# Output-gate products between the states and numerators, the inverse transform between the values' products, turned heads between projection products

## The edit

- The sixteen quarters of the inverse transform move from between the numerators to between the value products of the last two tiles. `gate_rows(0, ...)` moves ahead of these. VectorE's `hyena_out` moves ahead of the states.
- The 32 steps of the output-gate products are dealt out: one behind each state, one behind most numerators. Banks are assigned by fixed lists, and ScalarE's `output_gate` calls are split up.
- The projection's Hyena half runs its first output half for three tiles, then the second, with a turned head ahead of each; `hsum` gets a slot of its own, since `w_out`'s second half is loaded later, when the output-gate products are done.
- One expert load is issued ahead of that load; two more filling products are run while VectorE picks the experts' tokens.

The loop over the loads in SyncE's list only moved below `expert_tile` and is left out, as is unchanged context.

```diff
@@ -172,7 +172,7 @@
...
         usp = slot(2, 0, 2048).rearrange("p (w j n) -> p w j n", w=2, j=2)
-        hsum = slot(4, 0, 2048).rearrange("p (c n) -> p c n", c=NLT)
+        hsum = slot(2, 0, 2048).rearrange("p (c n) -> p c n", c=NLT)
         x0t = slot(4, 2048, 4096).rearrange("p (i t) -> p i t", i=NCH)
@@ -334,18 +334,17 @@
...
         N_VEC1, N_VEC2 = 8, 7
-        hy_bank, qk_bank, kc_bank, v_bank, o_bank, usp_bank = {}, {}, {}, {}, {}, {}
+        hy_bank, qk_bank, kc_bank, v_bank, usp_bank = {}, {}, {}, {}, {}
         ksp_bank, htl_bank, htc_bank = {}, {}, {}
...
         def mb_bank(h, d):
-            return (3 if h < 2 else 2) + d
-
-        def score_bank(h):
-            return h if h < 2 else 0
-
-        INV_BANK = [1, 1, 1, 2]
+            return (4 if h < 2 else 2) + d
+
+        SCORE_BANK = [2, 3, 1, 1]
+        INV_BANK = [0, 1, 0, 1]
+        O_BANK = [6, 7, 0, 0]
         usq = moe[:, 3072:3584].rearrange("p (c n) -> p c n", n=DV)
@@ -448,10 +430,27 @@
...
+                if LOADS[n][0:2] == ("o", 1):
+                    sp.wait_ge(S["p_inv"], NCH)
+                    expert_tile(1, 0)
...
             sp.wait_ge(S["p_w"], done_count("i", 5))
             expert_tile(0, 0)
-            sp.wait_ge(S["p_inv"], NCH)
-            expert_tile(1, 0)
             sp.wait_ge(S["p_num"], 16)
@@ -815,15 +814,38 @@
...
 
+            def inverse(m):
+
+                i, c = divmod(m, NLT)
+                b = INV_BANK[i]
+                if c == 0:
+                    take(b)
+                t = slice(RESIDUES[c] * P, (RESIDUES[c] + 1) * P)
+                for wv in range(2):
+                    x = mm(B[b][:, t], folded(c, wv)[:, i * P:(i + 1) * P], idft[:, wv, c, :], start=(wv == 0), stop=(wv == 1))
+                if c == NLT - 1:
+                    x.then_inc(S["p_inv"], 1)
+                    users[b] = (S["v_inv"], i + 1)
+
             w = weights("i", 4).rearrange("p (k n) -> p k n", k=KD)
+            done_quarters = 0
             for t in range(NTT):
+                if t == NLT:
+                    gate_rows(0, 0, 0)
                 b = next_bank()
...
                     x = mm(B[b][:, :], ht[:, k, t * P:(t + 1) * P], w[:, k, :], start=(k == 0), stop=(k == KD - 1))
-                x.then_inc(S["p_v"] if t < NTT - 1 else S["p_w"], 1)
+                    if k == KD - 1:
+                        x.then_inc(S["p_v"] if t < NTT - 1 else S["p_w"], 1)
+                    if (t, k) == (NLT, 4):
+                        pe.wait_ge(d_inv, 16)
+                        pe.wait_ge(S["v_cx"], 1)
+                    n = 0 if (t, k) < (NLT, 4) else 1 if t == NLT else 1 + k % 2
+                    for _ in range(n):
+                        inverse(done_quarters)
+                        done_quarters += 1
                 v_bank[t] = b
                 users[b] = (S["a_v"], t + 1)
-            gate_rows(0, 0, 0)
 
@@ -862,22 +884,30 @@
...
 
-            states(0, 2 * (NTT - 1))
-
-            rotation[:] = [6, 7, 5]
-            w = weights("i", 5).rearrange("p (k n) -> p k n", k=KD)
-            for c in range(NLT):
-                b = next_bank()
-                for k in range(KD):
-                    x = mm(B[b][:, :], ht[:, k, LC + c * P:LC + (c + 1) * P], w[:, k, :], start=(k == 0), stop=(k == KD - 1))
-                x.then_inc(S["p_o"] if c < NLT - 1 else S["p_w"], 1)
-                o_bank[c] = b
-                users[b] = (S["a_o"], c + 1)
-                if c == 0:
-                    pe.wait_ge(S["v_mt"], 1)
-                    prepare(0)
-                if c == 2:
+            wo_in = weights("i", 5).rearrange("p (k n) -> p k n", k=KD)
+
+            def gate_products(n0, n1):
+
+                for n in range(n0, n1):
+                    c, k = divmod(n, KD)
+                    if k == 0:
+                        take(O_BANK[c])
+                    x = mm(B[O_BANK[c]][:, :], ht[:, k, LC + c * P:LC + (c + 1) * P], wo_in[:, k, :],
+                           start=(k == 0), stop=(k == KD - 1))
+                    if k == KD - 1:
+                        x.then_inc(S["p_o"] if c < NLT - 1 else S["p_w"], 1)
+                        users[O_BANK[c]] = (S["a_o"], c + 1)
+
+            gate_products(0, 2)
+            pe.wait_ge(S["v_mt"], 1)
+            prepare(0)
+            gate_products(2, 3)
+            for n in range(2 * (NTT - 1)):
+                if n == 5:
                     prepare(1)
+                states(n, n + 1)
+                gate_products(3 + n, 4 + n)
+            gate_products(13, 16)
 
@@ -899,35 +929,17 @@
...
 
...
-
             pe.wait_ge(S["v_st"], 2 * (NTT - 1))
-            pe.wait_ge(d_inv, 16)
-            pe.wait_ge(S["v_cx"], 1)
-            done_quarters = 0
+            done = 16
             for n in range(NH * NLT):
                 numerator(n)
-                if n == 1:
+                if n == 3:
                     prepare(2)
-
-                quarters = 2 if n in (1, 12, 13) else 0 if n == 0 or n > 13 else 1
-                for _ in range(quarters):
-                    inverse(done_quarters)
-                    done_quarters += 1
                 if n == 7:
                     prepare(3)
-
+                more = 2 if n in (11, 12) else 0 if n > 13 else 1
+                gate_products(done, done + more)
+                done += more
 
@@ -943,11 +955,8 @@
...
 
-            wo = [weights("o", i).rearrange("p (k n) -> p k n", k=KD) for i in range(2)]
-            hy_ks, ml_ks = range(NCH), range(NCH, KD)
-            for c in range(NLT - 1):
-                project(c, hy_ks)
-            for i in range(NLT):
+            def heads_turned(i):
+
                 pe.wait_ge(S["v_hn"], i + 1)
@@ -955,12 +964,23 @@
...
                 users[b] = (S["a_yt"], i + 1)
+
+            hy_ks, ml_ks = range(NCH), range(NCH, KD)
+            wo = [weights("o", 0).rearrange("p (k n) -> p k n", k=KD)]
+            for c in range(NLT - 1):
+                project(c, hy_ks, (0,))
+            wo += [weights("o", 1).rearrange("p (k n) -> p k n", k=KD)]
+            for c in range(NLT - 1):
+                heads_turned(c)
+                project(c, hy_ks, (1,))
+            heads_turned(3)
             mod_turn(2, 6)
+            for c in range(NLT - 1):
+                pe.wait_ge(S["a_yt"], c + 1)
+                project(c, ml_ks)
+                if c == 0:
+                    gate_rows(1, 2, 6)
             pe.wait_ge(S["a_yt"], NLT)
-            project(0, ml_ks)
-            gate_rows(1, 2, 6)
-            project(1, ml_ks)
-            project(2, ml_ks)
 
@@ -1020,7 +1040,7 @@
...
 
-            keep_busy(0, 7)
+            keep_busy(0, 9)
             pe.wait_ge(S["v_th"], 1)
@@ -1334,21 +1354,28 @@
...
 
-            act.wait_ge(S["p_st"], 10)
-            for c in range(NLT):
+            def output_gate(c):
+
                 if c < NLT - 1:
...
                     act.wait_ge(S["p_w"], done_count("i", 5))
-                a.activation(og[:, c, :], B[o_bank[c]][:, :], ACT.Tanh, scale=0.5).then_inc(S["a_o"], 1)
-                if c == 1:
-                    decays(0)
+                a.activation(og[:, c, :], B[O_BANK[c]][:, :], ACT.Tanh, scale=0.5).then_inc(S["a_o"], 1)
+
+            decays(0)
             decays(1)
+            act.wait_ge(S["p_st"], 10)
+            output_gate(0)
+            output_gate(1)
             for n in range(NH * NLT):
...
                     decays(n // 4 + 1)
-                if n in (6, 10, 14):
+                if n == 7:
+                    output_gate(2)
+                if n == 13:
+                    output_gate(3)
+                if n in (7, 11, 14):
                     head_squares(n // 4 - 1)
@@ -1793,8 +1820,16 @@
...
             fold()
+            def hyena_out(i):
+                dve.wait_ge(S["p_inv"], i + 1)
+                times = x0t[:, i, :].rearrange("p (t r) -> p r t", r=4)
+                v.tensor_tensor(times, times, B[INV_BANK[i]][:, :].rearrange("p (r t) -> p r t", r=4), ALU.mult)\
+                    .then_inc(S["v_inv"], 1)
+
             gate_row_out(0)
-            states(0, 2 * (NTT - 1))
+            mod_rows(2)
+            for i in range(NCH):
+                hyena_out(i)
 
@@ -1812,23 +1847,22 @@
...
                     dve.wait_ge(S["a_e"], 2 * h + d + 1)
-                    v.tensor_tensor(ebufs[h % 2][:, d, :], ebufs[h % 2][:, d, :], B[score_bank(h)][:, :], ALU.mult).then_inc(S["v_sw"], 1)
-            for h in range(2):
-                weights_of(h)
-                times_scores(h)
-            mod_rows(2)
+                    v.tensor_tensor(ebufs[h % 2][:, d, :], ebufs[h % 2][:, d, :], B[SCORE_BANK[h]][:, :], ALU.mult).then_inc(S["v_sw"], 1)
+            weights_of(0)
+            states(0, 2)
+            times_scores(0)
+            states(2, 5)
+            dve.wait_ge(S["g_kw"], 2 * (NTT - 1))
+            weights_of(1)
+            states(5, 8)
+            times_scores(1)
+            states(8, 2 * (NTT - 1))
 
...
```

(59 more changed lines are left out.)

## The program it belongs to

```python
z = h @ w_in[li]
y_hy = hyena_group(z[..., :HY_COLS], *hyena_w)      # x0 * irfft(rfft(v * x1) * rfft(k)), 512 columns
y_ml, hc_ml, oc = mlstm_group(z[..., HY_COLS:], zc_ml, ml_gate_b[li], ml_norm[li])
y = jnp.concatenate([y_hy, y_ml], axis=-1) @ w_out[li]
x = x + g1 * rmsnorm(y, post_norm1[li])
h2 = modulated_norm(x, pre_norm2[li], sh2, sc2)
y2 = ec_moe(h2, w_router[li], w_exp_gate[li], w_exp_up[li], w_exp_down[li])
...
# inside the mLSTM, for each chunk of 128 tokens, 4 heads, 2 directions:
s = jnp.einsum('bhtk,bhsk->bhts', qt, kt) * w_intra
num = jnp.einsum('bhts,bhsv->bhtv', s, vt) + w_inter[..., None] * jnp.einsum('bhtk,bhkv->bhtv', qt, C)
h = num / jnp.maximum(jnp.abs(den), jnp.exp(-m_t))[..., None]
C_new = w_c[..., None, None] * C + jnp.einsum('bhs,bhsk,bhsv->bhkv', w_s, kt, vt)
...
# output gate, after the norm of each head
return (hn * jax.nn.sigmoid(o.astype(jnp.float32))).astype(o.dtype)
```

## Where the time went without the edit

| what | us |
|---|---|
| median of three runs (lowest, highest) | 1346.31 (1345.71, 1348.92) |
| the profiled execution: its own time | 1343.69 |
| the profiled execution: its span | 1341.7 |
| TensorE matmul busy | 1214.1 (90%) |
| VectorE busy / ScalarE busy | 351.2 / 187.4 |
| values' products, 195.93 to 237.13 (96 matmuls) | 41.36 |
| states, 239.03 to 246.7 | 7.7 |
| waits of TensorE in the states, five | 0.20 each |
| waits of TensorE among the numerators, at 290.14 and 295.86 | 0.46, 1.47 |
| end of the last numerator, start of the projection | 322.80 |
| Hyena half of the projection (48 matmuls, from 322.80) | 20.76 |
| waits of TensorE in the turned heads, 345 to 348 | 0.89 + 0.41 + 0.41 + 0.23 |
| granted clock, 281.6 to 297.5 | 1.00 |
| granted clock, 297.5 to 318.1 | 0.50 |
| granted clock, 318.1 to 322.8 | 1.00 |
| granted clock, 405.9 to 413.1 | 0.80 |
| DMA in the slices from 436 us to the last | 426 to 429 GB/s |

### Its profile

How to read it: one execution, slowest core, us unless ns; L and a number is a source line. 1 busy time by engine, 2 the same in 40 slices (tenths; PEclk the granted TensorE clock), 3 DMA queues, 4 the chain that set the end, 5 groups by cost and what they waited for, 6 DMA issues and landing times.

```text
span 1341.7 us, 12931 instructions
## 1 busy us (share of the span) xinstructions
PE 1214.1 (90%) x5270; PEld 515.0 (38%) x5270; DVE 351.2 (26%) x625; ACT 187.4 (14%) x388; POOL 30.6 (2%) x56
## 2 busy tenths in 40 slices
PE   5899999999999999999889798988979898897986
PEld 2444454466464353343324233322423332242322
DVE  3776737345342110210201021020102102010213
ACT  3400020023330110110101101010110101011012
POOL 2000010000000001000000000000000000000000
PEclk9999999997999999999999999999999999999999
DMA  9965310134238999999999999999999999999993
GB/s 349 401 232 201 132 63 0 64 126 171 82 121 359 417 428 426 428 428 428 428 428 428 428 429 429 427 428 429 429 428 427 429 428 428 429 429 427 427 427 161
DMA packets 44777, 455.56 MB, mean 340 GB/s; under 512 B 6192, under 2 KB 6304, under 8 KB 16970
## 3 DMA queue, kind: packets, MB, share of 16 engines
q1 hardware_dynamic: 44098, 454.94, 81.2%
q10 hardware_dynamic: 264, 0.11, 0.1%
q0 software_dynamic: 384, 0.07, 0.0%
HBM read 453.01 MB, written 2.10 MB: 339 GB/s over the span
## 4 chain that ended last, share of the span: by engine, by line
PE 58%; DMA 33%; DVE 6%; issue 1%; ACT 1%; SPq 1%; DVEq 0%; ACTq 0%
DMA ring<-in_w_exp_up 28%; PE B L1131 15%; PE B L1100 11%; PE B L717 6%; PE B L941 4%; PE B L1042 4%; PE B L822 3%; DMA ring<-in_w_exp_down 3%; PE B L872 2%; DMA ring<-in_pos 2%; PE B L1192 2%; PE B L767 2%; DVE moe L2006 1%; PE B L1113 1%; DVE yacc L1997 1%
## 5 line engine op out<-in xcount | busy, mean ns | idle before, releaser
L1100 PE MATMUL B<-ring,moe 128*64 128x512 f32 x2032 | 454.9, 596 | 76.3 <-DMA ring<-in_w_exp_up 42.3
L1100 PEld LDWEIGHTS B<-ring,moe 128*64 128x64 f32 x2032 | 139.3, 137 | 385.3 <-issue 247.0
L2006 DVE TENSOR_TENSOR moe<-moe,B 64x512 f32<-64x512 f32 x64 | 43.8, 685 | 699.9 <-PE B L1100 698.6
L1131 PE MATMUL B<-ring,moe 128*64 128x512 f32 x1008 | 221.1, 594 | 5.0 <-DMA ring<-in_w_exp_down 4.8
L1131 PEld LDWEIGHTS B<-ring,moe 128*64 128x64 f32 x1008 | 71.2, 137 | 143.3 <-issue 138.3
L1411 ACT ACTIVATE moe<-B 64x512 f32<-64x512 f32 x64 | 37.9, 592 | 413.9 <-PE B L1100 412.7
L717 PE MATMUL B<-ring 128*128 128x512 f32 x192 | 83.6, 594 | 0.0
L1192 PE MATMUL B<-moe 128*128 128x512 f32 x112 | 56.7, 618 | 4.6 <-DVE yacc L1997 4.1
L1042 PE MATMUL B<-moe,xl 128*128 128x128 f32 x448 | 55.1, 281 | 0.0
L1042 PEld LDWEIGHTS B<-moe,xl 128*128 128x128 f32 x448 | 53.9, 196 | 0.0
L1421 ACT ACTIVATE moe<-B 64x512 f32<-64x512 f32 x31 | 18.4, 593 | 251.8 <-PE B L1131 251.4
(11 more groups left out here) (335 smaller groups left out, 807.2 us busy)
## 6 DMA issues: line engine op xcount, KB each, us to landing
ring<-in_w_exp_up SPq DMA_DIRECT2D x64, 2048.0 KB, 31.9
ring<-in_w_exp_gate SPq DMA_DIRECT2D x63, 2048.0 KB, 30.4
ring<-in_w_exp_down SPq DMA_DIRECT2D x63, 2048.0 KB, 34.5
ring<-in_w_in SPq DMA_DIRECT2D x6, 2048.0 KB, 9.4
ring<-in_w_mod SPq DMA_DIRECT2D x10, 1024.0 KB, 7.9
ring<-in_w_mod SPq DMA_DIRECT2D x4, 2048.0 KB, 14.6
fr<-in_w_mod SPq DMA_DIRECT2D x6, 1024.0 KB, 9.5
ring<-in_w_out SPq DMA_DIRECT2D x2, 2048.0 KB, 7.9
```

The source lines that it names most:

```text
L1100: x = mm(B[n][rows, :], xst[:, 2 * q + k, CAP * e2:CAP * (e2 + 1)], w[:, k, n * CH:(n + 1) * CH], start=(q == 0 and k == 0), stop=(q == 3 ...
L1131: x = mm(B[bank][CAP * half:CAP * (half + 1), :], src[:, q // 2, k * P + at:k * P + at + CAP], wd[:, k, half * CH:(half + 1) * CH], start= ...
L2006: v.tensor_tensor(hid[o, n // 2, :], sil[o, n // 2, :], B[n][o, :], ALU.mult).then_inc(S["v_hid"], 1)
```

## On the chip

New time over old: 0.9872, so faster.

| what | before | after |
|---|---|---|
| median of four runs (us) | 1346.11 | 1329.35 |
| lowest and highest (us) | 1345.71, 1348.92 | 1327.38, 1331.73 |
| ratio, 95% interval | | 0.9872 (0.9849 to 0.9895) |
| profiled execution: time, span (us) | 1343.69, 1341.7 | 1328.10, 1326.1 |
| TensorE matmul busy (us) | 1214.1 | 1206.1 |

The account below looks back on a forecast made before the run. TensorE was taken to set the end, so its savings before 391 us come off it: 8.8 + 1.9 + 1.0 + 1.9 - 1.3 = 12.3 us, giving 1334 us, range 1329 to 1341 us.

Parts of the forecast that it names:

- the size of the clock's fall: Among the numerators, 297.5 to 318.1 us: 20.6 us at clock 0.50 hold work of about 11.8, so 8.8 us lost.
- the wait ahead of the first turned head: After the last numerator: 10.4 us of projection against heads ready after 11.7 us; 1 to 1.5 us waited, 1.3 subtracted.
- TensorE sets the end: From the last projection product on, the chain shifts as a whole; TensorE's savings before 391 us come off the end.
- the clock would stay up because VectorE gets time: Among the numerators: 0.87 us products behind each let VectorE and ScalarE free banks; waits and fall go, 8.8 us for the fall.
- The waits at the turned heads: At the turned heads: waits for ScalarE's copies (0.89, 0.41, 0.41, 0.23) get covered by projection products, saving 1.9 us.
- five waits of 0.20 us: In the states stage: waits of 0.2 us each go, saving about 1.0 us.
- the waits cost 2.2 us, not 1.9: Among the numerators: the two waits of 0.46 and 1.47 us go, saving 1.9 us.
- 8.8 + 1.9 + 1.0 = 11.7: Forecast savings from the clock's fall, the waits among the numerators and the waits in the states.
- a forecast of 12.3: Whole kernel: total saving 8.8 + 1.9 + 1.0 + 1.9 - 1.3 = 12.3 us.
- Two more filling products: In a wait of 2.45 us: two more products, 1.7 us, fit and cost nothing.
- The way to a slower kernel: Clock falls over a stretch with gate products: 40 us at half speed cost 20 us, about 1354 us; slower 0.02.

## Afterwards

### Why the prediction was right and where it missed

The main cause of the 16.8 us (1346.11 to 1329.35 us) is the one that was forecast: TensorE no longer drops to half its clock among the numerators. That is worth about 11 us. The kernel before has executions with a mean clock of 0.993 or more, with a median of 1334.4 us, and executions with 0.989 or less, with a median of 1345.2 us. With 6.9 us of pure filling among its numerators it keeps the clock in ten of ten executions and takes 1340.3 us. The changed kernel with its gate products gathered ahead of the numerators falls to 0.50 again for 10 us and takes 1336.4 us. That the fall stands among the numerators in every slower execution is inferred from these runs, as there is one trace only, of an execution of 1343.69 us. The other 5 us (1334.4 - 1329.35 = 5.1) are mostly waits of TensorE that went.

The Trainium skill, page "TensorE: Matmul & The Clock Gate", section "Part 1: The HAM clock gate", gives 1.2 and 2.4 GHz as the two levels of the gate. The trace of the kernel before agrees, with 0.50 from 297.5 to 318.1 us and 1.00 in the stretches on both sides. The same page, section "HAM oscillation — how this bites in real kernels", describes matmuls that lose their clock again and again to waits for a DMA between them. Here the waits were for VectorE: the clock fell behind 0.46 and 1.47 us among short products, and did not fall behind two of 1.42 and 1.43 us among wide ones.

The time came out 4.7 us under the forecast of 1334 us, at the low edge of its range. Two terms of the sum were wrong, the size of the clock's fall and the wait ahead of the first turned head. Point by point:

- That TensorE sets the end and the rest shifts as a whole was right. The first load behind the last projection product came 14.5 us earlier, the span ended 15.6 us earlier; of the other 1.1 us, 0.4 came between the first and the last wait for expert weights and 0.5 in the last of these waits (34.51 to 33.99 us).
- That the clock would stay up because VectorE gets time was right in direction. The first step that failed is the size of this term, put at 8.8 us. It was read from one profiled execution, 1343.69 us at a clock of 0.989, and taken off a median of 1346.31 us. Over many executions the fall costs 10.8 us between the two groups' medians, and up to 15 us; the median of 1346.11 us lies 11.7 us above that of the executions that keep their clock, 2.9 us more than forecast. The hint lay in the profile: the profiled execution was below all the timed ones, whose lowest was 1345.71 us.
- In the traced execution itself the term was 9.4 us. It had been scaled by a numerator with its quarter of the inverse transform at 1.81 us; undisturbed they take 1.72 (284.90 to 286.62). The products from 297.55 to 318.18 us, 20.63 us in all, take 11.2 at full clock: 2.17 for the two groups ahead of a head's numerators (as from 281.64 to 283.81), 4 x 1.72, 1.18 for a numerator (318.18 to 319.36) and 0.98 for two quarters (319.36 to 320.34). The lines of the undisturbed numerator, with the next one from 286.62:

```profile
284.90 0.70 PE L891 MATMUL B<-ring,moe 64*128 64x258 f32 x2
285.53 0.71 PE L897 MATMUL B<-yacc,ring 128*128 128x129 f32 x4
286.08 0.61 PE L910 MATMUL B<-ring 128*128 128x128 f32 x4
```

- The second step that failed is the wait of 1 to 1.5 us that was expected ahead of the first turned head (a tile of heads that TensorE transposes); nothing was waited. The 11.7 us that VectorE needed after the last numerator were carried over unchanged, but its last addition had stood behind a backlog of its own and of ScalarE's sums of squares of the heads. With that gone it came 1.3 us instead of 3.6 us after the last numerator, and the tile was ready in 9.5 us, 0.9 us before it was wanted. This is 1.3 us of the miss.
- The waits at the turned heads were put at 1.9 us, the sum of the idle times, and cost 2.7 us: 25.5 us before against 22.8 after for the same products, and 25.5 again with the turned heads alone put back behind the projection products. The same in the states: five waits of 0.20 us, put at 1.0 us, while ten states took 7.66 us against 10 x 0.6 = 6.0 without waits, so 1.7. And among the numerators: by the starts around them the waits cost 2.2 us, not 1.9. A wait showed an idle time and cost 0.1 to 0.2 us more; part of that is overlap that goes, as states listed with 0.66 us each start 0.59 us apart when nothing is waited for.
- Up to the last numerator the traced pair saved 11.8 us, and the forecast had 8.8 + 1.9 + 1.0 = 11.7. This fit is luck. The fall and the waits took 9.4 + 2.2 + 1.7 = 13.3 us, and some 1.5 of them were paid for the dealing out, which the sum had put at nothing: a gate product takes 0.95 us between numerators (273.50 to 274.45) and 1.06 between states (250.03 to 251.09), but 0.87 among its like. So in the traced pair (15.6 us against a forecast of 12.3) the miss is 1.3 us of a wait that did not come, 0.8 at the turned heads and 1.1 behind the first expert load. Of the 4.5 us between the medians' 16.8 and the 12.3, the clock term is 2.9.
- Two more filling products cost nothing, as forecast, and brought next to nothing: from the last projection product's load to the first gathering product of the experts it takes 21.67 us against 21.76, at a clock of 0.92 against 0.93. The wait of 2.45 us went, and with it the fall to 0.50 behind it, but in the changed kernel's trace the clock fell earlier, behind a wait of 0.97 us ahead of 384.72 us (0.50 from 385 to 387 us, 1.00 from 388 us on). The kernel before had the same wait ahead of 399.24 us and kept 1.00.

- The way to a slower kernel, a fall over a stretch with gate products in it, did not come: the four executions have clocks of 0.994 to 0.996, and in one execution with two waits of 1.4 us put among the numerators the clock stayed at 1.00.

What exactly in the mix of short products and waits brings the clock down is left open. Two waits of 1.4 us with wide products between the numerators (1330.6 us), and short filling products without a wait (1343.6 us with 13.9 us of added work) both kept it at 1.00, but each in one execution, and the kernel before kept its clock in 14 of 31.

### What to carry to other kernels

Deal long, independent products out between short ones that depend on a slower engine: the other engines catch up behind them, and here TensorE's waits and the fall of its clock went (1346.11 to 1329.35 us). It is not free: a product of 0.87 us took 0.95 to 1.06 us among short ones. When a profile shows a fall of the clock, its price is not the one of that execution: take the mean clock of several executions, times the span (0.996 against 0.984 of 1345 us is 16 us, and the times differ by 15.5), and compare the profiled execution with the timed median before using its lengths. Price a wait by the distance between the starts around it, not by the idle time in brackets, and when the time that an engine needs after the last product is carried over, subtract the backlog that the change takes out of it.

### What the runs showed of the hardware that was not expected

- The same kernel has two groups of times, 10.8 us apart at their medians, with different mean clocks: 14 executions of 1333.6 to 1337.9 us (clock 0.993 or more) and 17 of 1342.5 to 1349.4 us (0.989 or less), on two chips. That the fall among the numerators makes the difference rests on one trace and on the filling in the next point, not on a trace of each.
- Added work can remove the slower group: with 6.9 us of filling all ten executions lie within 2.8 us.
- Once down, the clock stayed at 0.50 for 20.6 us in which TensorE was busy all the time (20.60 of 20.60 us) with short products, and it was back at 318.1 us with short products still running. In the changed kernel with its gate products gathered ahead of the numerators it was down from about 310.8 to 321.0 us, with wide products from 316.67 us on.
- The same waits brought the clock down in one execution and not in another. Behind waits of 0.9, 0.4 and 0.4 us at the turned heads it fell to 0.50 (344.0 to 347.0 us) in the kernel before with filling, and stayed at 1.00 in the kernel before.
